# A slot table built by bf16 indicator matmuls, in four steps instead of three

## What was changed

The indicator matrices become bf16. The first holds the token's place in its tile plus one, the second a power of two that names the tile; VectorE takes the tile number and the place apart again in `token_table`, which grows from two table operations to nine. The 64 pairs are placed in four turns of the loop (18, 18, 18 and 10 pairs) instead of three (22, 22 and 20), and `token_table` moves from turn 6 to turn 7. SyncE's queue issues the stores of the last two tiles, and the copies of block 1's rows stand ahead of the wait for the stores and of the weight split of block 1.

```diff
@@ -35,6 +35,7 @@
 CONV = 38536
 ROW = D + EXP
 PAIR_RING = 6
+PLACED = (0, 18, 36, 54, 64)
 GROUPS = 8
 PER_GROUP = EXP // GROUPS
 TOP_K = 8
...
@@ -176,7 +177,7 @@
         x_hi = nc.alloc_sbuf_tensor_at("x_hi", [P, 2 * D], F32R, offset=main_at + 4 * (RING + 4096))
         x_lo = nc.alloc_sbuf_tensor_at("x_lo", [P, 2 * D], F32R, offset=main_at + 4 * (RING + 6144))
         y_sb = [slot_mem[:, 0:D], wring[:, 3 * D:4 * D]]
-        pair_t = [slot_mem[:, 2 * P * i:2 * P * (i + 1)] for i in range(PAIR_RING)]
+        pair_t = [slot_mem[:, P * i:P * (i + 1)].bitcast(BF16) for i in range(PAIR_RING)]
         wr_sb = wring[:, 4096 + 2048:4096 + 2048 + 512].rearrange("p (k e) -> p k e", k=KD)
         wshd_sb = wring[:, 4096:4096 + 2048].rearrange("p (k n) -> p k n", k=KF)
         wshgu_sb = wring[:, 0:4096].rearrange("p (g k f) -> p g k f", g=2, k=KD)
...
@@ -190,7 +191,7 @@
         tri = cst[:, C_TRI:C_TRI + P]
         ones = cst[:, C_ONE:C_ONE + P]
         iota = cst[:, C_IOTA:C_IOTA + P]
-        row_less_big = cst[:, C_ROW:C_ROW + NT]
+        row_plus_one = cst[:, C_ROW:C_ROW + 1]
         eps = cst[:, C_EPS:C_EPS + 1]
         st = sb("st", 160)
 
...
@@ -256,6 +257,8 @@
         b8 = sel_sum[:, 64:64 + NT * TOP_K]
         j8 = sel_sum[:, 128:128 + NT * TOP_K]
         b8_i = sel_sum[:, 192:192 + NT * TOP_K].bitcast(I32)
+        found = sel_sum[:, 256:256 + MAXBLK]
+        found_t = sel_sum[:, 384:384 + MAXBLK]
 
         def load_ag(sp, c):
 
...
@@ -547,10 +550,10 @@
             act.wait_ge(s["hsT_done"], b + 2)
             act.activation(hsT2[par], ps[7][:, 0:F], ACT.Copy).then_inc(s["hsT_ev"], 1)
 
-        def store_acc(act, j):
-
-            act.wait_ge(s["acc_ready"], 2 * (j + 1))
-            act.dma_start(out_t[j], x2[:, j, :]).then_inc(s["acc_first" if j < NT // 2 else "acc_out"], 16)
+        def store_acc(eng, j):
+
+            eng.wait_ge(s["acc_ready"], 2 * (j + 1))
+            eng.dma_start(out_t[j], x2[:, j, :]).then_inc(s["acc_first" if j < NT // 2 else "acc_out"], 16)
 
         def all_blocks(eng, nblk, body):
 
...
@@ -662,8 +665,8 @@
             t, pair = n // TOP_K, pair_t[n % PAIR_RING]
             if n >= PAIR_RING:
                 dve.wait_ge(s["pair_done"], n - PAIR_RING + 1)
-            dve.tensor_scalar(pair[:, 0:P], iota, j8[:, n:n + 1], None, ALU.is_equal).then_inc(s["pair_ready"], 1)
-            dve.tensor_scalar(pair[:, P:2 * P], iota, b8[:, n:n + 1], row_less_big[:, t:t + 1], ALU.is_equal, ALU.mult).then_inc(s["pair_ready"], 1)
+            dve.tensor_scalar(pair[:, 0:P], iota, j8[:, n:n + 1], row_plus_one, ALU.is_equal, ALU.mult).then_inc(s["pair_ready"], 1)
+            dve.tensor_scalar(pair[:, P:2 * P], iota, b8[:, n:n + 1], 2.0 ** (8 * t + 1), ALU.is_equal, ALU.mult).then_inc(s["pair_ready"], 1)
 
         def next_rows(dve, b, u):
             dve.tensor_copy(idx_g[:, u:u + 1], idx_all[:, bass.ds(b, 1)]).then_inc(s["idx_ready"], 1)
...
@@ -740,6 +743,8 @@
                 gu_in(sp, e, e)
             for e in range(NDN - 1):
                 dn_in(sp, 1, e)
+            for j in range(NT - 2, NT):
+                store_acc(sp, j)
             sp.wait_ge(s["tab_ready"], 3)
 
             for e in range(2, 4):
...
@@ -1015,8 +1020,8 @@
                             mm = pe.matmul(ps[2 + n][:, :], hsT2[j % 2][:, P * k:P * k + P], wshd_sb[:, k, 512 * n:512 * n + 512],
                                            start=(k == 0), stop=(k == KF - 1))
                         mm.then_inc(s["shd_done"], 1)
-                if 4 <= i <= 6:
-                    for n in range(22 * (i - 4), min(22 * (i - 3), NT * TOP_K)):
+                if 4 <= i <= 7:
+                    for n in range(PLACED[i - 4], PLACED[i - 3]):
                         place(pe, n)
 
             pe.sem_inc(s["gu_done"], 1)
...
@@ -1193,22 +1198,21 @@
                     if j >= 2:
                         act.wait_ge(s["shd_done"], 2 * (j - 1))
                     act.activation(hsT2[j % 2], ps[7][:, 0:F], ACT.Copy).then_inc(s["shT_ev"], 1)
-                if i >= 2:
+                if 2 <= i < NT:
                     store_acc(act, i - 2)
                 if i == NT - 1:
                     act.wait_ge(s["acc_first"], 16 * NT // 2)
                     first_block(act, 0, 0, None, split_hi, range(PIECES))
 
-            store_acc(act, NT - 1)
             act.wait_ge(s["tab_ready"], 3)
             nblk = act.value_load(end_i[0:1, EXP - 1:EXP], min_val=0, max_val=MAXBLK)
             act.sem_inc(s["hsT_ev"], 1)
             act.sem_inc(s["y_evA"], 1)
             copy_xT_act(act, 0, 0)
+            copy_xT_act(act, 1, 1)
             act.wait_ge(s["acc_out"], 16 * NT // 2)
             e1 = expert_of(act, 1)
             first_block(act, 1, e1, 0, split_hi, range(PIECES))
-            copy_xT_act(act, 1, 1)
             silu_act(act, 0, 0)
             copy_hT(act, 0, 0)
             first_block(act, 2, expert_of(act, 2), e1, split_hi, range(PIECES))
...
@@ -1419,7 +1423,15 @@
             def token_table():
                 dve.wait_ge(s["pair_done"], NT * TOP_K)
                 step(dve.memset(idx_all[:, MAXBLK:MAXBLK + 8], int(BIG)))
-                step(dve.tensor_scalar(idx_all[:, 0:MAXBLK], ps[6][:, 0:MAXBLK], BIG, None, ALU.add))
+                found_i, found_ti = found.bitcast(I32), found_t.bitcast(I32)
+                step(dve.tensor_copy(found, ps[6][:, 0:MAXBLK]))
+                step(dve.tensor_scalar(found_ti, found_i, 26, None, ALU.logical_shift_right))
+                step(dve.tensor_scalar(idx_all[:, 0:MAXBLK], found_ti, -8.0, 254.0, ALU.mult, ALU.add))
+                step(dve.tensor_scalar(idx_all[:, 0:MAXBLK], idx_all[:, 0:MAXBLK], 23, None, ALU.logical_shift_left))
+                step(dve.tensor_tensor(found, found, idx_all[:, 0:MAXBLK].bitcast(F32), ALU.mult))
+                step(dve.scalar_tensor_tensor(out=found, in0=found_ti, scalar=float(P), in1=found, op0=ALU.mult, op1=ALU.add))
+                step(dve.tensor_scalar(found_t, found, 0.5, BIG, ALU.is_lt, ALU.mult))
+                step(dve.scalar_tensor_tensor(out=idx_all[:, 0:MAXBLK], in0=found, scalar=-(16.0 * P + 1.0), in1=found_t, op0=ALU.add, op1=ALU.add))
                 dve.tensor_copy(idx_g[:, 0:4], idx_all[:, 0:4]).then_inc(s["idx_ready"], 1)
 
             def block_table():
...
@@ -1450,19 +1462,19 @@
                         dve.wait_ge(s["shd_done"], 2 * j + n + 1)
                         dve.tensor_tensor(x2[:, j, 512 * n:512 * n + 512], ps[2 + n][:, :], x2[:, j, 512 * n:512 * n + 512], ALU.add
                                           ).then_inc(s["acc_ready"], 1)
-                if 4 <= t <= 6:
-                    for n in range(22 * (t - 4), min(22 * (t - 3), NT * TOP_K)):
+                if 4 <= t <= 7:
+                    for n in range(PLACED[t - 4], PLACED[t - 3]):
                         slot_pairs(dve, n)
-                if t == 6:
+                if t == 7:
                     token_table()
 
             nblk = dve.value_load(end_i[0:1, EXP - 1:EXP], min_val=0, max_val=MAXBLK)
             dve.sem_inc(s["hs_ready"], 1)
             dve.sem_inc(s["y_evD"], 1)
             copy_xT_dve(dve, 0, 0)
+            copy_xT_dve(dve, 1, 1)
             e1 = expert_of(dve, 1)
             first_block(dve, 1, e1, 0, split_lo, range(PIECES))
-            copy_xT_dve(dve, 1, 1)
             weigh(dve, 0, 0, 0)
             first_block(dve, 2, expert_of(dve, 2), e1, split_lo, range(PIECES))
 
...
@@ -1488,8 +1500,7 @@
     c[:, C_TRI:C_TRI + P] = p[:, None] < p[None, :]
     c[:, C_ONE:C_ONE + P] = 1.0
     c[:, C_IOTA:C_IOTA + P] = p[None, :]
-    t = np.arange(NT)[None, :]
-    c[:, C_ROW:C_ROW + NT] = P * t + p[:, None] - BIG
+    c[:, C_ROW] = p + 1
     c[:, C_EPS] = EPS
     c[:, C_PID] = p
     c[:, C_BASE:C_BASE + MAXBLK + 8] = P * np.arange(MAXBLK + 8)[None, :]
```

## The computation

```python
order = jnp.argsort(flat_e)                      # flat_e: the 8 chosen experts of each token
sorted_e = flat_e[order]
counts = jnp.bincount(flat_e, length=N_EXPERTS)
padded = (counts + DISPATCH_BLOCK - 1) // DISPATCH_BLOCK * DISPATCH_BLOCK
start = jnp.cumsum(counts) - counts
pad_end = jnp.cumsum(padded)
pad_start = pad_end - padded
dest = pad_start[sorted_e] + jnp.arange(nk) - start[sorted_e]
slot_tok = jnp.full((n_slots,), n, jnp.int32).at[dest].set((order // TOP_K).astype(jnp.int32))
...
def expert_block(args):
    tok, w, e = args
    xb = h_pad[tok]
    y = (jax.nn.silu(xb @ w_gate[e]) * (xb @ w_up[e])) @ w_down[e]
    return y * w[:, None].astype(y.dtype)
...
shared = (jax.nn.silu(hf @ w_sh_gate) * (hf @ w_sh_up)) @ w_sh_down
```

## Baseline

| what | us |
|---|---|
| median of 3 runs (lowest to highest) | 1856.21 (1855.33 to 1858.37) |
| the profiled execution's own time | 1855.08 |
| its span in the profile | 1853.2 |
| TensorE busy in the span | 1788.0 (96%) |
| VectorE busy | 1035.9 (56%) |
| ScalarE busy | 710.1 (38%) |
| first indicator matmul starts | 826.36 |
| index copy for the first gathers starts | 881.02 |
| TensorE turns the rows of block 0, start | 896.07 |
| gate and up of block 0 start | 903.28 |
| gate and up of block 1 start | 912.00 |

### Its profile

How to read it: one execution, slowest core, us unless ns; L and a number is a source line. 1 busy time by engine, 2 the same in 40 slices (tenths; PEclk the granted TensorE clock), 3 DMA queues, 4 the chain that set the end, 5 groups by cost and what they waited for, 6 DMA issues and landing times.

```text
span 1853.2 us, 28900 instructions
## 1 busy us (share of the span) xinstructions
PE 1788.0 (96%) x7675; PEld 1260.8 (68%) x7676; DVE 1035.9 (56%) x1847; ACT 710.1 (38%) x1240; POOL 271.8 (15%) x210
## 2 busy tenths in 40 slices
PE   6999998999999999899899999999999999999998
PEld 5788865687888645445567667677676676776675
DVE  5389668676322125555455667645465565576553
ACT  5212347514311112100344556444444454465442
POOL 0000000000000000000122232233322222222232
PEclk9999989999999999999999999999999999999999
DMA  4211111011141211510487889977777888789973
GB/s 156 91 46 46 40 29 41 7 52 35 51 153 51 105 73 57 204 40 23 173 279 264 288 280 370 357 251 249 237 270 269 272 286 290 253 299 357 350 255 48
DMA packets 99223, 324.21 MB, mean 175 GB/s; under 512 B 15392, under 2 KB 48288, under 8 KB 74208
## 3 DMA queue, kind: packets, MB, share of 16 engines
q1 hardware_dynamic: 68816, 241.89, 34.3%
q0 software_dynamic: 28048, 73.20, 16.7%
q10 hardware_dynamic: 2304, 8.39, 1.1%
HBM read 299.02 MB, written 56.89 MB: 192 GB/s over the span
## 4 chain that ended last, share of the span: by engine, by line
PE 87%; DMA 6%; DVE 3%; ACT 2%; issue 1%; SPq 0%; ACTq 0%; DVEq 0%
PE ps L404 24%; PE ps L421 15%; PE ps L930 14%; PE ps L959 6%; DMA main<-w_up 5%; PE ps L843 5%; PE ps L874 5%; PE ps L391 4%; PE ps L948 3%; PE ps L856 2%; PE ps L383 2%; PE ps L1015 1%; PE ps L411 1%; PE ps L361 1%; ACT probs L529 1%
## 5 line engine op out<-in xcount | busy, mean ns | idle before, releaser
L421 PE MATMUL ps<-main,rest 128*128 x736 | 331.2, 593 | 0.0
L449 DVE TENSOR_TENSOR w_lo<-main,w_hi (+1 forms) x256 | 296.7, 1219 | 26.2 <-ACT w_hi L443 26.1
L404 PE MATMUL ps<-w_hi,x_hi 128*128 (+1 forms) x752 | 301.5, 401 | 4.5 <-DVE x_lo L675 3.5
L404 PE MATMUL ps<-w_hi,x_lo 128*128 (+1 forms) x752 | 294.4, 392 | 0.0
L404 PE MATMUL ps<-w_lo,x_hi 128*128 (+1 forms) x752 | 293.7, 391 | 0.0
L443 ACT ACTIVATE w_hi<-main (+1 forms) x256 | 257.0, 1061 | 37.4 <-SPq L294 36.5
L421 PEld LDWEIGHTS ps<-main,rest 128*128 128x128 f32 x736 | 132.7, 190 | 132.2 <-issue 132.2
L684 DVE SCALAR_TENSOR_TENSOR rest<-rest,ps 128x256 f32<-128x256 f32 x93 | 61.9, 666 | 193.4 <-ACT rest L568 192.7
L675 DVE TENSOR_TENSOR x_lo<-ps,x_hi 128x512 fp32r<-128x512 f32 x188 | 121.1, 686 | 82.0 <-ACT x_hi L544 82.0
L404 PEld LDWEIGHTS ps<-w_hi,x_hi 128*128 128x128 f32 x752 | 141.7, 188 | 33.1 <-issue 6.6
L404 PEld LDWEIGHTS ps<-w_hi,x_lo 128*128 128x128 f32 x752 | 141.3, 188 | 30.1
(11 more groups left out here) (238 smaller groups left out, 2510.9 us busy)
## 6 DMA issues: line engine op xcount, KB each, us to landing
main<-w_gate SPq DMA_DIRECT2D x64, 1024.0 KB, 6.9
main<-w_up SPq DMA_DIRECT2D x64, 1024.0 KB, 9.7
main<-w_down SPq DMA_DIRECT2D x64, 1024.0 KB, 11.7
g_raw<-w_in SPq DMA_DIRECT2D x16, 512.0 KB, 3.8
x_first<-x SPq DMA_DIRECT2D x8, 512.0 KB, 8.0
ag_raw<-w_in SPq DMA_DIRECT2D x8, 512.0 KB, 7.0
wo_sb<-w_o SPq DMA_DIRECT2D x1, 4096.0 KB, 15.4
main<-x SPq DMA_DIRECT2D x8, 512.0 KB, 3.3
```

The lines of the kernel that those rows point to most:

```text
L404: mm = pe.matmul(ps[2 + par][:, :], xp[:, cols], gu_cols(wp, e, k), start=(k == 0 and i == 0), stop=(k == KD - 1 and i == 2))
L421: mm = pe.matmul(ps[4 + n][:, :], hsT2[par][:, P * k:P * k + P], dn_cols(e, k, n), start=(k == 0), stop=(k == KF - 1))
L449: dve.tensor_tensor(w_lo[:, bass.ds((e % 2) * GU + j * PIECE, PIECE)], raw_gu[:, bass.ds((e % NGU) * GU + j * PIECE, PIECE)], w_hi[:, bass ...
```

## Forecast, written ahead of the run

TensorE and VectorE were taken as level in the placing steps, with everything later TensorE's chain. +1 us (block 0's later start) and +3 us (clock) gave 1860 us, range 1853 to 1865 us.

## Measured

The edit hardly moved the run time (+0.43%).

The changed kernel takes 1863.71 us (median of 6 runs, 1862.60 to 1866.71) against 1855.87 us for the kernel before in the same comparison: a ratio of 1.0043, 95% interval 1.003 to 1.0055. It is 7.8 us slower. The profiled execution has a span of 1861.7 us, against 1853.2 us before.

What follows compares the result with a forecast made beforehand.

Steps and rivals of the forecast that it cites:

- its two causes: Block 0's start moved by the later table and gather, +1 us; half-clock gate and up matmuls behind placing steps, +3 us.
- VectorE's pace: Placing steps: VectorE goes on at about 0.45 us a pair, since the operand costing 0.07 us more only changes indicator.
- a lead of 1.2 us: Each placing step: VectorE starts pairs about 1.2 us after TensorE is free; nearly cancelled by steps ending some 0.4 us sooner.
- The clock would cost 1 to 1.7 us behind each of three steps: Gate and up matmuls behind a step start at half clock, TensorE mostly waiting 9 us per step; some 3 us.
- low activity: Said to drop TensorE's clock already to 0.75 within a placing step and 0.66 after idle time ahead of the blocks.
- Turn 7 would start 5 us sooner: Shared expert's loop: three steps of 18 pairs let turn 7 start some 5 us sooner.
- The late table and gather: Turn 7 to block 0: table about 2.5 us, gather landing near 898 to 899; block 0's copy 0 to 2 us later.
- The way to a faster kernel: Rival: both bf16 indicators cost 0.19 us, 64 x 0.07 us come back, clock holds; about 1853 us; faster given 0.18.

## Review

### Why the prediction was right or wrong

The forecast was 1860 us, slower, within 1853 to 1865 us; 1863.7 us was measured. The direction and its two causes were right; the sizes were not: 4 us forecast, 7.8 us measured.

The main cause of the slowdown is TensorE's clock behind the bf16 placing steps. The shared expert's gate and up groups, 6.88 us each before the change, took 8.40, 9.32 and 9.78 us behind the three steps of the changed kernel, 6.9 us more, with the granted clock at 0.50 as they began. Two runs show that it is the waiting TensorE and not the schedule. With unused matmuls added in the steps, themselves bf16, all three groups went back to 6.88 us and the kernel's ratio to the one before fell from 1.0043 to 1.0019. With the float32 indicators and their short table put back, all else as changed, the groups were at 6.88 us too, and the ratio was 0.9997. The clock of all timed runs goes the same way: averaged over the execution it was 0.981 to 0.984 in the six runs of the changed kernel, 0.988 to 0.993 in 31 runs of the kernel before, and 0.989 to 0.992 in the ten runs of either of these two. "TensorE: Matmul & The Clock Gate" in the Trainium skill, section "Part 1: The HAM clock gate", puts the principle as "the default state is throttled, and activity releases the throttle"; the traces agree, since with matmuls added the three groups went from 8.40, 9.32 and 9.78 us back to 6.88 us.

The rest comes from a comparison of single traces, from the down projection of turn 4 of the shared expert's loop up to the turning of block 2's rows: bf16 costs 6.6 us in four steps, four steps instead of three 2.8 us, and the new order of stores and copies gives 1.9 us. These are differences along one row of kernels, so they add up by construction to the 7.4 us between the traces of the first and the last; the times show 7.8 us. The 6.6 us hold one more cost than the clock's. The nine table operations stand between the last placing matmul and the gather of block 0's rows, and put 2.0 us on the chain (3.5 us from that matmul to the gather's issue, against 1.5 us with the short table). They hardly show in the sum, because 1.6 us came back behind the gather: more of the half-clock time fell under its wait than in the float32 kernel.

Point by point:

- VectorE's pace would not change, 0.45 us a pair, the dearer operand only moving to the other indicator: right. The changed kernel's pairs start 0.45 us apart (the dearer operand costs 0.06 us in the trace and not 0.07). The indicators turned bf16 but what they are computed from stayed float32. "VectorE: DVE Perf Modes" in the Trainium skill, section "What auto-detection actually checks", asks for every tensor to be 16-bit for the modes that 16-bit data adds; the trace agrees, as the bf16 indicators took 0.35 and 0.29 us and the float32 ones 0.34 and 0.28 us. So the bf16 matmuls only traded TensorE's work for waiting.
- A fourth step would add a lead of 1.2 us, in which VectorE starts and TensorE waits, and bf16 would end each step 0.4 us sooner; the two would nearly cancel: in part. A step of 18 pairs, from the end of one down projection to the next gate and up, took 9.21 us with bf16 against 9.39 us with float32: 0.2 us a step, 0.7 us in four steps against the lead of 1.2 us.
- The clock would cost 1 to 1.7 us behind each of three steps, some 3 us in all: right in kind, mis-sized. It cost 1.5, 2.4 and 2.9 us. This is the step that failed. Three times 1 to 1.7 us is 3 to 5 us, so the sum took its own low end, and even the high end is no more than one fall that the kernel before has inside a float32 step. That one, with a mean clock of 0.75 over 4 us and 0.83 over the next 4, is worth 1.7 us of full clock (4 x 0.25 and 4 x 0.17). It was laid to low activity, although TensorE counts as busy for all of those 8 us. By the same sum the falls of the three bf16 steps are worth 3.4, 5.1 and 5.1 us. The third has 0.93 and 0.50 in the two windows of 4 us inside the step, then still 0.50 over the first 4 us of the group and 0.79 over the next 4. Of its 5.1 us, 2.9 fell on the group.
- Turn 7 would start 5 us sooner: right but for the clock. With float32 indicators in four steps it came 4.6 us sooner; in the changed kernel, with 6.9 us lost to the clock ahead of it, 1.7 us later.
- The late table and gather would cost 0 to 2 us, partly repaid by the stores, 1 us in the sum: near, in part by luck. Four steps instead of three cost 2.8 us in float32 and 3.5 us in bf16, and the stores and copies alone repaid 1.9 us, which leaves 0.9 or 1.6 us. The table took 2.6 us, as forecast (2.5 us). But 3 us were taken for the gather to land and it took 4.55 us from its issue, with block 0's rows waiting for it; and where the clock fell in this stretch, which the forecast did not price, moved it by up to 3.6 us between traces.
- The way to a faster kernel, both indicators at 0.19 us and the clock holding, did not happen on either count.

The gather's wait and the clock also trade with each other. In the changed kernel part of the half-clock time fell under the gather's wait, and the blocks' first gate and up group ran at 5.49 us. With the steps filled, the fall came after that wait instead, on the blocks' first matmuls, and took 3.6 us back there. So of the 6.1 us that filling the steps won ahead of turn 7, 2.5 us were left in the traces; by the ratios of all runs it was about 4.5 us, with some 3.6 us either way. How much would be left with a filled start-up as well was not tried.

### What to carry to other kernels

Before making one side of a producer and consumer pair cheaper, compare their paces: at 0.454 us a pair against VectorE's 0.44 to 0.45, a cheaper matmul could save only the last one of each step. Then read the clock behind the stretch: a TensorE that now waits there may hand the next, unchanged matmuls a half clock, as it did here in all three steps. A stage moved later to even out the load should be followed to its consumer. Between the float32 kernels in three and in four steps, stores and copies in the same new order, ten pairs fewer saved 4.5 us ahead of turn 7; behind it, the ten pairs, the table and the gather that hung on them took 7.3 us more.

### What the runs showed of the hardware that had not been expected

- Added, useless matmuls shortened the kernel: 192 more of them, and the ratio went from 1.0043 to 1.0019.
- The clock fell without a long pause of TensorE. In the bf16 steps it did one matmul of 0.23 to 0.29 us for each pair of 0.45 us, over 8 us, and was granted 0.50 before the step ended.
- Float32 steps are not free of falls. The kernel before has a mean clock of 0.75 over 4 us in its third step, and the one with only the order of stores and copies changed 0.59 in its second, both with 0.50 over 2 us of it. The groups behind took 6.88 us all the same, as both falls were over when they began.
- For 128 elements a row, a VectorE compare with two scalars read from memory kept the next instruction back 0.25 us, one with a single such scalar 0.19 to 0.20 us, in float32 and in bf16 output alike.
- Where the fall of the clock lands moved with small shifts of the work: the first gate and up groups of the block loop took 6.06 and 5.75 us before the change and 5.49 and 7.35 us with only the order of stores and copies changed.
